# Three block sums of a fast matrix product made by accumulating transfers, the fourth on VectorE

**Profiler page.** How to read it: one execution, slowest core, us unless ns; L and a number is a source line. 1 busy time by engine, 2 the same in 40 slices (tenths; PEclk the granted TensorE clock), 3 DMA queues, 4 the chain that set the end, 5 groups by cost and what they waited for, 6 DMA issues and landing times.

```text
span 2616.8 us, 42862 instructions
## 1 busy us (share of the span) xinstructions
PE 2584.4 (99%) x16554; PEld 2239.9 (86%) x16554; DVE 1801.2 (69%) x2641; ACT 1554.9 (59%) x2202; POOL 849.9 (32%) x443
## 2 busy tenths in 40 slices
PE   9999999999999999999999999999999999999999
PEld 7888998888888998888889999988878899999787
DVE  6873645876863745876876787368768767873686
ACT  5655665656565655656565745665655657456655
POOL 0007672000017675000008754810100187548100
PEclk9999999999999999999999999999999999999999
DMA  9546548547545548548548732585485387425752
GB/s 287 178 132 178 145 152 252 172 152 242 182 131 176 145 161 252 181 136 251 180 111 191 172 83 82 175 252 180 134 257 178 98 202 161 86 78 186 241 185 97
DMA packets 349931, 447.20 MB, mean 171 GB/s; under 512 B 30398, under 2 KB 239296, under 8 KB 349728
## 3 DMA queue, kind: packets, MB, share of 16 engines
q1 hardware_dynamic: 347984, 442.80, 56.8%
q10 hardware_dynamic: 816, 1.21, 0.1%
q0 software_dynamic: 928, 0.45, 0.1%
HBM read 443.31 MB, written 1.05 MB: 170 GB/s over the span
## 4 chain that ended last, share of the span: by engine, by line
PE 88%; ACT 4%; SPq 3%; DVE 2%; DMA 2%; issue 1%; DVEq 0%; ACTq 0%
PE PS L610 27%; PE PS L612 26%; PE PS L611 26%; SPq L403 1%; PE PS L863 1%; ACT wp L634 1%; DMA ring<-in_ffn_w_up_dram 1%; PE PS L1284 1%; DMA ring<-in_ffn_w_in_dram 1%; PE PS L1357 1%; DVE wp L642 1%; ACT xh L1494 1%; SPq L431 1%; PE PS L1347 1%; PE PS L1087 1%
## 5 line engine op out<-in xcount | busy, mean ns | idle before, releaser
L642 POOL TENSOR_TENSOR wp<-ring,wp 128x1024 fp32r<-128x1024 f32 (+2 forms) x332 | 786.0, 2385 | 1480.1 <-ACT wp L634 1479.7
L634 ACT ACTIVATE wp<-ring 128x1024 fp32r<-128x1024 f32 x712 | 746.7, 1054 | 558.5 <-PE PS L610 370.0
L642 DVE TENSOR_TENSOR wp<-ring,wp 128x1024 fp32r<-128x1024 f32 x380 | 459.4, 1221 | 198.5 <-ACT wp L634 198.1
L610 PE MATMUL PS<-wp,xh 128*128 128x512 f32 (+2 forms) x1440 | 567.2, 394 | 3.9 <-DVE wp L642 2.3
L612 PE MATMUL PS<-wp,xl 128*128 128x512 f32 (+2 forms) x1440 | 557.7, 387 | 0.0
L611 PE MATMUL PS<-wp,xh 128*128 128x512 f32 (+2 forms) x1312 | 506.9, 386 | 0.0
L610 PE MATMUL PS<-xh,wp 128*128 128x256 f32 x1536 | 444.8, 290 | 0.1
L612 PE MATMUL PS<-xh,wp 128*128 128x256 f32 x1536 | 434.4, 283 | 0.0
L611 PE MATMUL PS<-xl,wp 128*128 128x256 f32 x1536 | 434.3, 283 | 0.0
L610 PE MATMUL PS<-wp,hh 128*128 128x512 f32 x832 | 329.1, 396 | 5.9 <-ACT W L1623 5.9
L610 PEld LDWEIGHTS PS<-wp,xh 128*128 128x128 f32 x1440 | 270.5, 188 | 68.3 <-issue 8.9
(11 more groups left out here) (354 smaller groups left out, 3526.3 us busy)
## 6 DMA issues: line engine op xcount, KB each, us to landing
ring<-in_mix_w_in_dram SPq DMA_DIRECT2D x256, 256.0 KB, 3.8
ring<-in_ffn_w_in_dram SPq DMA_DIRECT2D x224, 256.0 KB, 3.6
ring<-in_ffn_w_down_dram SPq DMA_DIRECT2D x176, 256.0 KB, 3.6
ring<-in_w_in_dram SPq DMA_DIRECT2D x176, 256.0 KB, 3.0
ring<-in_ffn_w_out_dram SPq DMA_DIRECT2D x176, 256.0 KB, 3.8
W<-in_ffn_w_in_dram SPq DMA_DIRECT2D x64, 512.0 KB, 7.0
ring<-in_ffn_w_gate_dram SPq DMA_DIRECT2D x112, 256.0 KB, 3.2
ring<-in_ffn_w_up_dram SPq DMA_DIRECT2D x112, 256.0 KB, 4.0
```

The source lines that it names most:

```text
L610: first_ = mm(o, w[0], x[0], start=start, stop=False, skip_group_check=True)
L634: act_(dst, src, ACT.Copy).then_inc(hi_ready, 1)
L642: (engine or v_).tensor_tensor(dst, src, part_views(t, wh)[0], ALU.subtract).then_inc(lo[t.slot()], 1)
```

**Starting point.**

- median of 3 runs: 2618.75 us (2618.14 to 2620.67)
- the profiled execution: its own time, its span: 2618.59 us, 2616.8 us
- TensorE matmuls busy: 2584.4 us, 99% of the span
- VectorE, ScalarE, GpSimd busy: 1801.2, 1554.9, 849.9 us
- share of the chain that ended last: TensorE 88%, ScalarE 4%, VectorE 2%, transfers 2%
- hardware queue of the loads: 442.80 MB, 56.8% of the 16 engines' span
- queue of GpSimd's transfers: 928 packets, 0.45 MB
- landing of half a raw block (512 KB), three kinds of weights, median: 6.5, 7.0 and 7.8 us
- granted clock: 0.999 of full speed

**Computes.**

```python
def swiglu(h, w_gate, w_up, w_down):
    return (jax.nn.silu(h @ w_gate) * (h @ w_up)) @ w_down

def swiglu_ffn(h, w_in, w_out):
    gate, up = jnp.split(h @ w_in, 2, axis=-1)
    return (jax.nn.silu(gate) * up) @ w_out
```

**Modification.** The block sums t2, t3 and t4 change their signs, and the activation sums with them, so that additions alone make them: ScalarE writes -b11 into t1 and -b22 into t2. Transfers on GpSimd's queue then add b12 to t1 (t1 = b12 - b11), t2 to b12 (t3 = b12 - b22), and t1 to t2 (t2 = t1 - b22). VectorE adds b21 and t2 for t4. Each transfer waits until the one before has landed. b22 is loaded ahead of b12. VectorE's low parts of M5 and its fourth sum wait for the third transfer.

```diff
@@ -279,6 +279,7 @@
...
         blocks_in = {n: sem(f"weight_block_loaded_{n}") for n in ("b11", "b12", "b21", "b22")}
+        summed_in = {n: sem(f"weight_blocks_summed_{n}") for n in ("t1", "t2", "t3")}
...
@@ -446,7 +447,7 @@
...
                 load_block(sp, p, name, gate, up)
-            blocks = (("b11", "M1"), ("b12", "M7"), ("b22", "M3"), ("b21", "M2"))
+            blocks = (("b11", "M1"), ("b22", "M3"), ("b12", "M7"), ("b21", "M2"))
             for c in range(PLAIN):
...
@@ -650,8 +651,10 @@
...
                 e.wait_ge(blocks_in[RAW_OF[n]], blocks_landed(s, p))
+            elif n == "M4":
+                e.wait_ge(ff[2].sem, ff[2].at(f"{tag}.T4.{p}"))
             else:
-                e.wait_ge(ff[2].sem, ff[2].at(f"{tag}.{RAW_OF[n].upper()}.{p}"))
+                e.wait_ge(summed_in[RAW_OF[n]], blocks_landed(s, p) // 2)
...
@@ -1627,6 +1630,11 @@
...
+            def negated(p, dst, src):
+                e.wait_ge(blocks_in[src], blocks_landed(s, p))
+                act_(raw[dst], raw[src], ACT.Copy, scale=-1.0).then_inc(ff[1].sem, ff[1].did(f"{tag}.{dst}n.{p}"))
             hi = lambda p, n: high_sum(e, t, ff, s, tag, p, n)
...
@@ -1669,9 +1677,13 @@
...
                 chunk(c)
+                if c == 3:
+                    negated(0, "t1", "b11")
                 if c == 4:
...
                 high(e, t, 2)
+                if c == 4:
+                    negated(0, "t2", "b22")
             silu(PLAIN - 2)
...
@@ -1681,7 +1693,11 @@
...
                 chunk(c)
-            high(e, t, 4)
+            high(e, t, 1)
+            negated(1, "t1", "b11")
+            high(e, t, 1)
+            negated(1, "t2", "b22")
+            high(e, t, 2)
             middle()
...
@@ -2287,17 +2303,17 @@
...
                 own("S1")
-                v_.tensor_tensor(sq[:, front, q1], sq[:, front, q0], sq[:, front, q1], ALU.subtract).then_inc(
+                v_.tensor_tensor(sq[:, front, q1], sq[:, front, q1], sq[:, front, q0], ALU.subtract).then_inc(
                     ff[2].sem, ff[2].did(f"{tag}.S3"))
...
                 own("S3")
-                v_.tensor_tensor(sq[:, front, q0], sq[:, back, q1], sq[:, front, q0], ALU.subtract).then_inc(
+                v_.tensor_tensor(sq[:, front, q0], sq[:, front, q0], sq[:, back, q1], ALU.subtract).then_inc(
                     ff[2].sem, ff[2].did(f"{tag}.S2"))
...
                 own("S2")
-                v_.tensor_tensor(sq[:, back, q0], sq[:, back, q0], sq[:, front, q0], ALU.subtract).then_inc(
+                v_.tensor_tensor(sq[:, back, q0], sq[:, back, q0], sq[:, front, q0], ALU.add).then_inc(
                     ff[2].sem, ff[2].did(f"{tag}.S4"))
...
@@ -2305,34 +2321,19 @@
...
-            def block(p, n, a_, b_):
-                v_.tensor_tensor(raw[n], raw[a_], raw[b_], ALU.subtract).then_inc(
-                    ff[2].sem, ff[2].did(f"{tag}.{n.upper()}.{p}"))
-            def block1(p):
-                e.wait_ge(blocks_in["b11"], blocks_landed(s, p))
-                e.wait_ge(blocks_in["b12"], blocks_landed(s, p))
-                block(p, "t1", "b12", "b11")
-            def block2(p):
-                e.wait_ge(blocks_in["b22"], blocks_landed(s, p))
-                own(f"T1.{p}")
-                block(p, "t2", "b22", "t1")
-            def block3(p):
-                own(f"T2.{p}")
-                block(p, "t3", "b22", "b12")
             def block4(p):
                 e.wait_ge(blocks_in["b21"], blocks_landed(s, p))
+                e.wait_ge(summed_in["t2"], blocks_landed(s, p) // 2)
                 if p == 0:
...
                     e.wait_ge(ff[0].sem, ff[0].at(f"{tag}.M4.{p - 1}"))
-                block(p, "t4", "b21", "t2")
-            def low_whole(p, n, unread):
-                own(f"{unread}.{p}")
+                v_.tensor_tensor(raw["t4"], raw["b21"], raw["t2"], ALU.add).then_inc(
+                    ff[2].sem, ff[2].did(f"{tag}.T4.{p}"))
+            def low_whole(p, n):
+                if n == "M5":
+                    e.wait_ge(summed_in["t2"], blocks_landed(s, p) // 2)
                 low_sum(e, t, n).then_inc(lo[t.slot(SUM_OF[n])], 1)
...
@@ -2349,14 +2350,14 @@
...
                     gated(c - 1)
-                low_whole(p, "M3", "T3")
-                low_whole(p, "M7", "T3")
+                low_whole(p, "M3")
+                low_whole(p, "M7")
                 low_behind("M2", 0)
...
                 summed(p, bank(7), bank(7), u2s, "M3", "u2s", "c12")
-                low_whole(p, "M4", "T4")
+                low_whole(p, "M4")
                 summed(p, m5s, bank(6), m5s, "M7", "m5s", "c22")
...
@@ -2375,37 +2376,31 @@
...
             beside = {1: (sums0, lambda: None), 2: (sums1, sums3), 3: (sums2, sums4),
-                      4: (lambda: sums_low(0), lambda: sums_low(1)), 5: (lambda: block1(0), lambda: block2(0))}
+                      4: (lambda: sums_low(0), lambda: sums_low(1))}
             for c in range(1, PLAIN - 1):
...
                 turned(c - 1)
-                beside[c][0]()
+                if c in beside:
+                    beside[c][0]()
                 chunk(c)
                 low(e, t, 1)
-                beside[c][1]()
+                if c in beside:
+                    beside[c][1]()
                 low(e, t, 1)
...
             low(e, t, 1)
-            low_whole(0, "M1", "T1")
+            low_whole(0, "M1")
             turned(PLAIN - 2)
-            low_whole(0, "M5", "T2")
-            block3(0)
+            low_whole(0, "M5")
             block4(0)
...
                 chunk(c)
-            low(e, t, 1)
-            block1(1)
-            low(e, t, 2)
-            block2(1)
-            low(e, t, 1)
-            block3(1)
-            low(e, t, 2)
+            low(e, t, FRONT - 5)
+            low_whole(1, "M1")
+            low_whole(1, "M5")
             block4(1)
-            low(e, t, 3)
-            low_whole(1, "M1", "T1")
-            low_whole(1, "M5", "T2")
             two_chunks(1, *PAIRS[1])
...
@@ -2956,9 +2951,25 @@
...
+        def pool_sums(e, ff, s, tag, p):
+            at = blocks_landed(s, p)
+            add = lambda n, dst, src: e.dma_start(raw[dst], raw[src], accum_op=ALU.add).then_inc(summed_in[n], 16)
+            e.wait_ge(ff[1].sem, ff[1].at(f"{tag}.t1n.{p}"))
+            e.wait_ge(blocks_in["b12"], at)
+            add("t1", "t1", "b12")
+            e.wait_ge(ff[1].sem, ff[1].at(f"{tag}.t2n.{p}"))
+            e.wait_ge(summed_in["t1"], at // 2)
+            add("t3", "b12", "t2")
+            e.wait_ge(summed_in["t3"], at // 2)
+            add("t2", "t2", "t1")
         def pool_mix2(e, t):
+            ff = second["ffn"]
             low(e, t, 4 if env.lay else 2, nc.gpsimd)
+            for p in range(len(PAIRS)):
+                pool_sums(e, ff, stage2(env.lay, 0), "f0", p)
             t.k = FFN_TILES
...
@@ -2984,6 +2995,8 @@
...
             low(e, t, 3 * KB - AHEAD + 4, nc.gpsimd)
+            for p in range(len(PAIRS)):
+                pool_sums(e, ff, stage2(env.lay, 2), "f1", p)
...
@@ -3010,10 +3023,17 @@
...
                     low(e, t, 2, nc.gpsimd)
+                ff = first["ffn"]
+                for p in range(len(PAIRS)):
+                    pool_sums(e, ff, stage1(lay, 0), "f0", p)
                 t.k = FFN_TILES
                 low(e, t, T1 - 2 * FFN_TILES + 2, nc.gpsimd)
+                if lay < LAYERS - 1:
+                    for p in range(len(PAIRS)):
+                        pool_sums(e, ff, stage1(lay, 2), "f1", p)
             e.wait_ge(first["mix"][2].sem, first["mix"][2].at("mc3"))
             load_params2(e)
+            pool_sums(e, ff, stage1(lay, 2), "f1", 0)
             ok(p_.memset(tmask[:], 0.0))
...
@@ -3029,6 +3049,7 @@
...
                 ok(p_.memset(DU["U", c][half[1], :, half[0]], 0.0), "masks" if c == 1 else None)
+            pool_sums(e, ff, stage1(lay, 2), "f1", 1)
             for lay in range(LAYERS):
...
                 pool_mix2(e, Tiles(lay * T2 + LAYERS * T1))
```

**Estimate beforehand.** The prediction took TensorE to bound the kernel, hardly ever idle. Second-pair transfers 22 us late, minus 6 us gained in first pairs, made it 16 us slower: about 2635 us, range 2611 to 2725.

**After the run.** The edit cost 1.0% of the run time.

With the change the kernel takes 2644.85 us (median of 6 runs, 2639.24 to 2648.91), against 2617.95 us before (6 runs). The ratio is 1.0102, with a 95% interval from 1.0091 to 1.0112: about 27 us slower. The profiled execution took 2643.97 us, with a span of 2642.2 us.

What follows compares the result with a forecast made beforehand.

Steps and rivals of the forecast that it cites:

- The chain of transfers: Second pair: three 1 MB accumulating transfers at 9.5 us each end 2.8 us late, 8 times, 22 us; first pair in time.
- The destination's read as a reason for a long transfer: An accumulating transfer also reads its destination, so it was put at 9.5 us against 7 to 8 us for a load.
- The gain of 6 us from taking the third sum off VectorE in the first pair: First pair: M6's low parts come 2.3 us earlier, giving back 5.9 us of TensorE waits in 8 places.
- The sum (22 us late less 6 us gained, 16 us slower): Whole kernel: 22 us lost in second pairs minus 6 us gained in first pairs, 16 us slower.
- Ring loads delayed by the transfers: Transfers might delay ring loads; called a smaller risk because the ring runs some tiles ahead; no size given.

**Why the prediction was right, and what it missed.**

**The main cause.** The change loses because in the second pair of each feed-forward block three accumulating transfers must follow one another, about 9.4 us each (29 us from the first issue to the last landing), and the last one ends too late for TensorE. TensorE then waits 23 us in 8 second pairs, and the clock that drops behind the longer waits costs some 9 us. With the same transfers begun earlier (by 3.3 us in the first block) the kernel took 2609.26 us instead of 2644.85, faster than the 2619.24 us of the kernel before on that chip. With the second pair's sums put back on VectorE alone it took 2610.27 us.

**The chain of transfers: right.** The forecast took 9.5 us for a transfer of 1 MB, from the 7 to 8 us in which a block of the same size came in from HBM. The median was 9.4 us. The forecast had the first pair's two transfers in time (10.1 us allowed for each) and the second pair's three transfers 2.8 us late (8.6 us allowed for each). The trace showed the first pair in time but for 0.8 us in all, and 23.0 us of waits in 8 second pairs, 2.9 us each. That this is the forecast's 2.8 us is partly luck. One of the eight waits, 5.5 us, has another cause (below), and the other seven pairs lost 2.5 us each. In the first block the chain began at 122.4 us, not at 125, and took 29.0 us instead of 28.5, but TensorE was also about 1.2 us further on than forecast, so that the pair lost 1.98 us.

**The destination's read as a reason for a long transfer: borne out as far as the addition goes.** The forecast put an accumulating transfer above a load of the same size, since it must read its destination as well. With transfers that only copy, one landed in 6.3 us and took 2.9 us of all engines instead of 5.6. All waits for sum blocks were gone and the kernel took 2605.01 us. Whether the read or the adding takes the time was not separated.

**The gain of 6 us from taking the third sum off VectorE in the first pair: right in its size.** The profile put 8 waits of 0.74 us down to ScalarE's copy of M5. The forecast read them as waits for VectorE. With only the first pair's sums moved to transfers they vanished, and with nothing but the third sum made later they vanished as well, while ScalarE's copy still stood right behind M5. But the forecast spoke of one late low part, where VectorE's whole sequence in the pair is the limit. With all sums left on VectorE and only the third one moved behind the low parts of M6, a wait of 1.11 us came up at M3 instead, and the time stayed the same (ratio 1.0004).

**The sum (22 us late less 6 us gained, 16 us slower): a term was missing.** It took late microseconds one for one. Behind waits of 2.2 to 5.5 us TensorE was granted 1.2 GHz for a while, and its busy time rose by 8.7 us for the same matmuls. With this term, 22 - 6 + 9 is 25 us, against 25.4 us by which the span grew. The term is not the same for every long wait: with the first pair's sums back on VectorE the waits on the low parts were 25.8 us, but the clock's part was only about 3.4 us. The forecast of 2635 us was 10 us short, inside its range.

**The last block of the first model: not seen.** There the longest wait, 5.5 us, did not come from the length of the transfers. The chain was issued only at 1120.7 us, 7.7 us after ScalarE's first negated copy had ended (1111.13 plus 1.90), since GpSimd's queue had first waited 29.85 us for a product of the setup in order to fill a mask:

```profile
1111.13 1.90 ACT L1636 ACTIVATE W<-W 128x2048 f32<-128x2048 f32 x1
1119.78 0.67 POOL L3051 MEMSET W<- 64x256 f32 x2 [29.85 <-PE PS L1441]
1120.74 0.88 POOL L2957 DMA_DIRECT2D W<-W  x1 [0.30 <-POOL W L3051]
```

The forecast had read the second pair as the same everywhere.

**Ring loads delayed by the transfers: a small risk, as was said.** The down-projection loads landed in 5.5 us instead of 3.6 us with the DMA engines 0.99 busy, and with the chain begun earlier that was just the same, at 2609.26 us.

**A removed wait was worth more than it was booked at.** With the chain begun earlier, with one pair changed and with the plain copies, the kernel was 9 to 14 us faster than before, where the removed waits are 5.9 us. The kernel before, and below it the one with plain copies, around the start of M6 in the first pair:

```profile
97.09 0.39 PE L612 MATMUL PS<-wp,sums_behind 128*128 128x512 f32 x1
98.22 0.47 PE L610 MATMUL PS<-wp,hh 128*128 128x512 f32 x1 [0.74 <-ACT W L1623]
...
96.94 0.39 PE L613 MATMUL PS<-wp,sums_behind 128*128 128x512 f32 x1
97.16 0.39 PE L611 MATMUL PS<-wp,hh 128*128 128x512 f32 x1
```

From start to start it is 1.13 us with the wait and 0.22 to 0.23 us without, so it cost 0.9 us and not 0.74: without a wait the next matmul starts 0.16 us before the booked end of the one before it, and this overlap is lost as well. In all 8 places together that is 7.2 us. The intervals of the first two kernels reach down to 5 and 6 us of gain and hold this. For the copies (9 to 17 us) they don't: its profiled run was 11.2 us shorter, and the other 4 us lie in small differences all over the run, whose cause stays open.

**What to carry to other kernels.**

Price a chain of transfers by its links, one after another, and compare it with the time between the earliest start and the first reader: here a start 3 us earlier, and in one block a queue freed of another wait, decided between 27 us lost and 10 us gained. Look at what stands ahead of the first link on each queue that it needs (a copy behind a tile's high part on ScalarE, a mask behind a wait on GpSimd). And when a wait on an engine with much work is removed by a new order alone, expect it at the next reader: here it came back one product later, and only less work on that engine removed it.

**What the runs showed of the hardware.**

- An accumulating transfer of 1 MB within SBUF takes 5.6 us of the 16 DMA engines, a copy 2.9 us. They land in 9.4 and 6.3 us (medians) beside the weight loads. Issuing one keeps GpSimd 0.85 and 0.54 us.
- TensorE's clock fell to 1.2 GHz in or right behind idle times of 2.23, 3.10, 3.15 and 5.53 us. It did not fall behind two waits of 0.43 and 1.55 us, a few microseconds apart. The length of one wait doesn't decide it alone, and what does stays open: with only the second pair changed the clock stayed full over waits of 2.55 and 1.51 us, and dipped behind one of 1.82 us, as its windows show (length, busy us of TensorE's matmuls, its weight loads, VectorE, ScalarE and GpSimd, granted clock, DMA share, GB/s):

```profile
555.00:570.00 15.00, 10.94 (x47) 8.40 (x47) 12.07 (x7) 9.42 (x9) 0.00 (x0) 1.00 0.08 28
...
2060.00:2075.00 15.00, 13.18 (x50) 10.10 (x49) 10.79 (x6) 8.14 (x8) 0.00 (x0) 0.89 0.22 53
```
